# Three reorderings on VectorE and ScalarE in a float32 three-block transformer kernel

**Profiler page.** How to read it: one execution, slowest core, us unless ns; L and a number is a source line. 1 busy time by engine, 2 the same in 40 slices (tenths; PEclk the granted TensorE clock), 3 DMA queues, 4 the chain that set the end, 5 groups by cost and what they waited for, 6 DMA issues and landing times.

```text
span 1820.3 us, 33652 instructions
## 1 busy us (share of the span) xinstructions
PE 1774.7 (97%) x12856; PEld 1545.7 (85%) x12856; DVE 1343.2 (74%) x2410; ACT 1083.4 (60%) x1897; POOL 74.0 (4%) x91
## 2 busy tenths in 40 slices
PE   7999989989999999999999999999999999999998
PEld 5878868769888988889889988889888889998887
DVE  6766786768776678776688787758776679787765
ACT  5473273476726577754557577746774556667762
POOL 0000001004000000001000000000000000000001
PEclk9999999999999999999999999999999999999999
DMA  8214524302344315555533455554555643345553
GB/s 343 111 65 167 186 82 162 105 25 94 140 168 146 137 51 186 194 191 218 182 120 117 162 185 184 187 202 173 194 190 178 222 159 117 122 181 186 191 185 132
DMA packets 45241, 288.36 MB, mean 158 GB/s; under 512 B 5232, under 2 KB 6640, under 8 KB 13760
## 3 DMA queue, kind: packets, MB, share of 16 engines
q1 hardware_dynamic: 38528, 261.46, 39.8%
q0 software_dynamic: 6592, 25.21, 4.2%
HBM read 285.60 MB, written 1.05 MB: 157 GB/s over the span
## 4 chain that ended last, share of the span: by engine, by line
PE 87%; ACT 6%; DVE 4%; issue 3%; DMA 1%; POOL 0%; SPq 0%; DVEq 0%; ACTq 0%
PE bank L2430 26%; PE bank L2424 13%; PE bank L2431 13%; PE bank L2426 13%; PE bank L2425 13%; ACT work L1152 2%; PE bank L2723 2%; PE bank L2669 2%; ACT token_major L1131 1%; PE bank L2621 1%; DVE panels_lo L1570 1%; PE bank L2606 1%; ACT panels_hi L1008 1%; DVE bank L1735 1%; PE bank L2529 1%
## 5 line engine op out<-in xcount | busy, mean ns | idle before, releaser
L2430 PE MATMUL bank<-acts,panels_hi 128*128 128x512 f32 x2032 | 707.7, 395 | 0.8 <-DVE panels_lo L1570 0.7
L1570 DVE TENSOR_TENSOR panels_lo<-raw_panels,panels_hi 128x1024 fp32r<-128x1024 f32 x468 | 573.2, 1243 | 156.3 <-ACT panels_hi L1008 154.3
L1008 ACT ACTIVATE panels_hi<-raw_panels 128x1024 fp32r<-128x1024 f32 x468 | 483.9, 1054 | 248.7 <-PE bank L2426 153.1
L2431 PE MATMUL bank<-acts,panels_lo 128*128 128x256 f32 x2032 | 563.5, 277 | 0.0
L2430 PEld LDWEIGHTS bank<-acts,panels_hi 128*128 128x128 f32 x2032 | 381.1, 188 | 90.3 <-DVE panels_lo L1570 1.6
L2431 PEld LDWEIGHTS bank<-acts,panels_lo 128*128 128x128 f32 x2032 | 381.7, 188 | 0.2
L2424 PE MATMUL bank<-acts,panels_hi 128*128 128x256 f32 (+1 forms) x1120 | 351.3, 314 | 3.2 <-DVE modulation L1735 2.3
L2425 PE MATMUL bank<-acts,panels_hi 128*128 128x256 f32 (+1 forms) x1120 | 345.8, 309 | 0.0
L2426 PE MATMUL bank<-acts,panels_lo 128*128 128x256 f32 (+1 forms) x1120 | 345.6, 309 | 0.0
L2424 PEld LDWEIGHTS bank<-acts,panels_hi 128*128 128x128 f32 x1120 | 213.4, 191 | 21.2 <-issue 4.1
L2426 PEld LDWEIGHTS bank<-acts,panels_lo 128*128 128x128 f32 x1120 | 213.5, 191 | 10.9
(11 more groups left out here) (306 smaller groups left out, 1931.2 us busy)
## 6 DMA issues: line engine op xcount, KB each, us to landing
raw_panels<-weights SPq DMA_DIRECT2D x236, 1024.0 KB, 4.8
token_major<-modw POOLq DMA_DIRECT2D x28, 512.0 KB, 4.4
token_major<-weights SPq DMA_DIRECT2D x4, 1024.0 KB, 8.3
near_bias<-rpb POOLq DMA_DIRECT2D x12, 256.0 KB, 3.5
xT<-xin SPq DMA_DIRECT2D x4, 512.0 KB, 5.7
gates<-weights SPq DMA_DIRECT2D x2, 1024.0 KB, 9.7
near_bias<-weights SPq DMA_DIRECT2D x4, 512.0 KB, 6.9
token_major<-crows POOLq DMA_DIRECT2D x2, 1024.0 KB, 5.2
```

The costliest lines, as they stand in the source:

```text
L1008: act.activation(slot_hi(n, a, b), raw_of(n, a, b), ACT.Copy).then_inc(hi_ready, 1)
L1570: dve.tensor_tensor(slot_lo(n, a, b), raw_of(n, a, b), slot_hi(n, a, b).bitcast(F32), ALU.subtract).then_inc(lo_ready, 1)
L2430: pe.matmul(bank.rearrange("p (c t) -> p c t", c=2), whi_, with_rest(xhi_), start=start, stop=False, skip_group_check=True)
L2431: return pe.matmul(bank[:, 0:T], wlo_, xhi_, start=False, stop=stop, skip_group_check=True)
```

**Old kernel.**

| what | before |
| --- | --- |
| median of 3 runs | 1827.02 us (1824.99 to 1828.12) |
| the profiled execution: its time, its span | 1822.07 us, 1820.3 us |
| granted TensorE clock, share of full | 0.998 |
| busy: PE, PEld, VectorE, ScalarE | 97%, 85%, 74%, 60% |
| chain that ended last, by engine | PE 87%, ACT 6%, DVE 4%, issue 3% |
| PE busy in 1060 to 1242 us (within an up and a down projection) | 182.00 of 182 us |
| VectorE and ScalarE busy in that stretch | 135.25 and 117.32 us |
| DMA read rate over the span | 157 GB/s |

**Computes.**

```python
def layer(x, cx, ...):                       # first stack, 2 layers
    mod = c_silu @ ada_w + ada_b             # modulation: shift, scale, gate
    mod_c = cctx_silu @ ada_w + ada_b
    ...
    ux = jnp.concatenate([ya, yb, yc_], axis=-1) * jax.nn.silu(px[9])
    x = x + gate[:, None, :] * (ux @ w_out)

def _swiglu(h, wg, wu, wd):                  # second stack, twice in each of 2 layers
    return (jax.nn.silu(h @ wg) * (h @ wu)) @ wd
```

**Patch.** Three edits. First, the four modulation sums numbered 28 to 31 of the first group move from a place behind the split in mixer B's gate projection to the last step of mixer A's output projection, ahead of that split. Second, at the entry of the second block, the split of a panel's second half moves from behind the sums into the wait between them. Third, in the up projection, ScalarE rounds the first half of the panel two ahead before it copies the PSUM bank's rest, and VectorE splits that half before it adds and scales, where both did so after.

```diff
-                     "panel5": (17, 20), "out0": (20, 22), "out1": (22, 24), "out2": (24, 26), "out3": (26, 28), "gate0": (28, 32)},
+                     "panel5": (17, 20), "out0": (20, 22), "out1": (22, 24), "out2": (24, 26), "out3": (26, 32)},
...
# ScalarE, up(), each step
+                        round_half(n + 2, 0)
                         act.wait_ge(tick, now(tick, STEP_TICK[s]))
                         act.wait_ge(freed, now(freed, s - 1))
                         act.activation(tile4(up_rest(j), 2), step_rest(s), ACT.Copy).then_inc(rest_out, 1)
-                        round_half(n + 2, 0)
                         act.wait_ge(scaled, now(scaled, a + 1))
                         act.activation(gu[:, 0:T], gu[:, 0:T], ACT.Silu).then_inc(silu_ready, 1)
                         round_half(n + 2, 1)
...
# VectorE, entry_sums()
             dve.tensor_scalar(invb, banks[7][:, 0:T], eps, None, ALU.mult).then_inc(dve_chain, 1)
+            split_half(ONE["wout" + MIX1[-1], LAYERS - 1].at["panels"] + 3, 1)
             dve.wait_ge(dve_chain, chain.next())
             dve.wait_ge(sumb_done, ENTRY)
             dve.tensor_tensor(invb, banks[6][:, 0:T], invb, ALU.add).then_inc(both_scaled, 1)
...
                     entry_sums()
-                    split_half(st.at["panels"] + 3, 1)
                     inverse(rs[:, :], 5).then_inc(rs_ready, 1)
...
# VectorE, up(), each step
+                        split_half(n + 2, 0)
                         dve.wait_ge(rest_out, now(rest_out, a + 1))
                         dve.tensor_tensor(tile4(gu, 2), step_main(s), tile4(up_rest(j), 2), ALU.add).then_inc(freed, 1)
                         dve.wait_ge(rs_ready, now(rs_ready, scales))
                         dve.wait_ge(freed, now(freed, s + 1))
                         dve.tensor_tensor(tile4(gu, 2), tile4(gu, 2), bcast(rs[:, :], 1, 2), ALU.mult).then_inc(scaled, 1)
-                        split_half(n + 2, 0)
                         dve.wait_ge(silu_ready, now(silu_ready, a + 1))
                         dve.tensor_tensor(gu[:, T:2 * T], gu[:, T:2 * T], gu[:, 0:T], ALU.mult).then_inc(hid_gated, 1)
                         split_half(n + 2, 1)
                         dve.wait_ge(hhi_ready, now(hhi_ready, a + 1))
```

**Estimate beforehand.** The prediction took TensorE to bound the kernel and the up projection's new order to decide: 1827.0 + 49 lost in four up projections - 2.6 saved = 1873.5, with semaphore gaps 1875 us, between 1852 and 1898; chance of slower 0.92.

**Outcome.** The kernel now needs 3.0% more time.

| what | before | after |
| --- | --- | --- |
| median | 1826.01 us (1823.4 to 1828.12, 4 runs) | 1880.87 us (1879.96 to 1883.28, 4 runs) |
| ratio to before, 95% interval | | 1.0305 (1.0293 to 1.0318) |
| the profiled execution: its time, its span | 1822.07 us, 1820.3 us | 1883.28 us, 1881.5 us |
| granted TensorE clock | 0.998 | 0.996 |

A forecast was written before the change was run, and what follows sets the result against it.

The forecast's parts named there:

- The up projection is bound by TensorE: Up projection before the change: TensorE never waits, and a turn of two steps lasts 11.09 us.
- The new order's steps: Up projection after the change: plain step 5.54 us, step with table load 6.98 us, together 12.52 us a turn.
- lost per up projection: Up projection's new order: 1.43 us more a turn over 9 to 10 turns, roughly 12.3 us lost each, 49 in four.
- the first step: Start of each up projection: the new order adds 1.55 us there.
- a lead of the panels over TensorE: Up projection: split panels are about 2.5 us ahead of TensorE, and this is used up before time is lost.
- semaphore gaps: Added to the whole sum: they bring the forecast from 1873.5 to 1875 us.
- The sums moved ahead: Mixer B's gate: four sums of about 4.8 us mostly fit VectorE's 5.33 us idle time, saving about 2.3 us.
- the entry's split: Entry of the second block: splitting the panel's second half during the wait between the sums saves some 0.3 us.
- The other side: Up projection: the feeders' chain overlaps across steps, staying within 11.09 us a turn; kernel not slower, 1824.4 us; faster 0.05.

**Why the prediction was right, and which term was mis-sized.**

The main cause: in the up projection, rounding and splitting the next panel's half first puts them into one chain with add, scale, silu and second round, and each turn's silu table load is in that chain too. The chain lasts 12.53 us a turn where TensorE needs 11.09 us, so TensorE comes to wait for split panels. With the up projection's order put back alone, the kernel took 1822.8 us instead of 1880.9.

- *The up projection is bound by TensorE, at 11.09 us a turn.* Right for the kernel before. In two other kernels with the old order, both with the sums and the entry split moved, a turn in the first up projection took 11.30 us, with no waits there, so this pace itself varies by 2% between the profiled executions. Whether those two edits or chance did that is not shown.
- *The new order's steps take 5.54 and 6.98 us, 12.52 a turn.* Measured 5.46 and 7.14, together 12.60 us, in the first projection, and 12.53 us in the other three. It was worked out from start-to-start distances in the rows of before, on which two engines hand work to and fro. The same way of adding up foretold 11.7 us a turn with only ScalarE's order changed (measured 11.73 and 11.66), and 13.35 with only VectorE's (measured 13.34 and 13.27).
- *About 12.3 us are lost per up projection, 49 in four.* This is the term that was mis-sized: 58.1 us were lost (1880.9 less 1822.8; 59.5 us by the ratios to before). The terms were 13.5 us for 9 to 10 turns, plus 1.55 for the first step, less 2.5 for a lead of the panels over TensorE. They make 12.55, not 12.3, which is only 1 us over four. No run shows the 1.5 us that were added for semaphore gaps: the measured turns are those of the sum to 0.1 us. The runs show a simpler count. An up projection has 11 turns, so 10 distances between them, and each costs the chain's excess over 11.09. The turns are those of the first up projection and of the other three; the excess is added up over ten distances in each of the four:

| order in the up projection | measured turn, us | excess, us | measured above the old order, us |
| --- | --- | --- | --- |
| ScalarE rounds first, VectorE as before | 11.73, 11.66 | 23.5 | 26.2 |
| both, the change | 12.60, 12.53 | 58.3 | 58.1 |
| VectorE splits first, ScalarE as before | 13.34, 13.27 | 87.9 | 89.5 |

This count was made after the fact, and it is within 3 us for all three. The lead and the first step's delay about cancel. The whole loss lies in these loops: from VectorE's first add to its last one, the second up projection took 115.8 us before and 130.7 us after the change.

```profile
1066.88 0.69 DVE L2211 TENSOR_TENSOR work<-bank,work 128x512 f32<-128x512 f32 x1 [0.56 <-ACT work L1377]
...
1182.63 0.69 DVE L2211 TENSOR_TENSOR work<-bank,work 128x512 f32<-128x512 f32 x1 [0.88 <-ACT work L1377]
```
```profile
1084.95 0.69 DVE L2212 TENSOR_TENSOR work<-bank,work 128x512 f32<-128x512 f32 x1
...
1215.68 0.68 DVE L2212 TENSOR_TENSOR work<-bank,work 128x512 f32<-128x512 f32 x1
```

In all four it is 462.0 us before and 523.6 after, 61.6 us more in the two profiled executions. The rest of the program took 1358.3 and 1357.8 us. So all of the loss is in these loops, and there the turn stays at 12.52 to 12.53 us in three projections: the chain sets it, not TensorE's own pace.
- *The sums moved ahead save 2.3 us, the entry's split 0.3.* With these two alone the kernel was 0.12 to 0.31% faster than before, 2.2 to 5.7 us, which holds the 2.6. In the trace the wait of 2.31 us for the modulation sums is gone. The entry's 0.3 us is not borne out: with both edits alone a stall of TensorE of 0.31 us went, and one of 0.44 us soon after became 1.02 us. Neither edit was tried alone.
- *The other side: the chain overlaps across steps and stays within TensorE's turn.* It did not, with the table load in it. Without that load (and with a copy in place of the silu) the new order took 1832.6 us, and the old order 1824.3: the order costs 7.9 us instead of 59.5. So the load makes the difference between a chain that just fits and one that does not, while in the old order the load costs nothing that can be measured (ratio 0.9993, 0.9982 to 1.0005).

The load itself took 1283 ns in all 44 loads of the up projections. It starts 0.02 us after the end of the activation before it, and the next activation 0.01 us after its end. The whole detour, with the one-column activation behind the load, made a step 1.7 us longer (7.14 less 5.46). The same shows where ScalarE goes from the silu of the gates to the softmax's exponential, in the kernel after:

```profile
86.76 0.60 ACT L1337 ACTIVATE gates<-bank 128x512 f32<-128x512 f32 x1 [2.17 <-PE bank L2426]
87.37 1.28 ACT L1152 ACT_TABLE_LOAD   x1
88.67 0.69 ACT L1152 ACTIVATE work<-bank,softmax_stats 128x512 f32<-128x512 f32 x1
```

The Trainium skill, in "ScalarE: Activation LUTs", section "What ACT_TABLE_LOAD costs", has about 1283 ns for the load and about 1380 ns more for a drain, at every switch to a different set. The trace agrees on the first figure. It shows no gap for the second, neither in the up projections nor at that switch, and the measurement decides.

**What to carry to other kernels.**

When one engine bounds a loop and two others feed it by turns, write out the feeders' loop as a cycle, from start-to-start distances in the trace, with every table load in it, and compare its length with the bounding engine's turn. Here each distance between turns then cost the excess. Before work is done "first" for the next stage, see whether it still runs beside the other engine's work; here it went in front of what that engine waited for. What sums moved into an engine's idle time can pay is about the wait that they caused: here a wait of 2.31 us went, and the two small edits together saved 2.2 to 5.7 us.

**What the hardware showed that was not expected.**

TensorE has stretches of slightly different pace at the same granted clock. The two matmuls of one block start 0.347 us before the next two in most up projections of the old order, which makes 11.09 us for the 32 such pairs of a turn. They start 0.353 us before them, which makes 11.30 us, in most stretches of the new order without the table load. The first up projection of both kernels with the old order and the sums moved has that pace too. There was no wait in either kind of stretch, and the granted clock was 1.00 in both. In one window of 60 us that gave 341 matmuls instead of 347. What sets the one pace or the other is open. The kernel with that pace was also unusually steady (1831.8 to 1833.3 us in 7 runs, where the old order without the load spread from 1819.8 to 1826.7 in 10).
